# A gated hybrid decoder block on eight cores: the core's own 64 tokens taken out of the first FFN's big product and worked between its tiles

## The chip, the cores and the metric

One Trainium2 chip, eight cores in two dies of four. All cores run the same program on different tokens. The metric is the device time of the slowest core in microseconds. TensorE's clock has two levels here, 1.2 and 2.4 GHz; the profile gives the granted share of 2.4.

## What is computed

```python
h = concatenate([meta (16 tokens), x (512 tokens)])           # 528 x 1024
h = h + 0.5 * swiglu(rmsnorm(h, norm_ffn1), gate, up, down)   # first FFN, 2816 wide
u = rmsnorm(h, norm_mix)
gq, gk, gv, gr, glr, dq, dk, dv, iq, ik, iw, ga, gb = split(u @ w_in)
y_a = gla_mixer(gq, gk, gv, gr, glr)        # gated linear attention, 4 heads
y_b = dsa_mixer(dq, dk, dv, iq, ik, iw)     # the 128 best keys of each token, then softmax
merged = sigmoid(ga) * (y_a @ w_up_a) + sigmoid(gb) * (y_b @ w_up_b)
h = h + merged @ w_out
h = h + 0.5 * swiglu(rmsnorm(h, norm_ffn2), gate2, up2, down2)
out = rmsnorm(h, norm_final)[16:]
```

## The kernel before

Core c puts out 64 tokens ("own"). It computes the first FFN and the keys for a window of 528 tokens that ends with its own (`NT`; the own are the last 64, from column `OWN0` = 464 on), and everything else for the own 64 alone. Nothing is exchanged between cores.

**The big product** is the first FFN over 528 tokens, with features on the partitions. `STREAM` lists its 92 weight tiles: in six parts (`PARTS`, 3 3 4 4 4 4 hidden tiles) first the part's gate and up tiles, then eight down tiles with k = 3 or 4. Then come `misc` and `gk` 0 to 3 (index keys, low-rank gate, GLA keys). Weights and activations are each split into a high and a low fp32r half, and a product is three matmuls (`chunk_mm`). 528 columns don't fit a PSUM bank of 512, so each is issued as two of 264, in a pair of banks (`PAIR`, three pairs in turn). SP streams the tile into `raw` (three slots), ScalarE makes `wh` (`hi`), GpSimd makes `wl` (`lo`); VectorE and ScalarE evacuate.

**The own products** have 64 stationary columns of plain f32 and are issued in pairs, one for each half of PSUM's partitions (`own_mm`, `own_part`, `own_product`). Their weights come in loads of 2 MB (`LOADS`, DRAM `w_own`) into a ring of five slots, into which SP writes load n once the load that held the slot is used (`BEFORE`, `ring_free`); when large tiles are dead, five more regions serve as slots (`LATE`). SP issues strictly in order: five loads in four pieces each during the big product, the other 35 after it, up to `fd5` of the second FFN.

After the big product TensorE does misc, gk, with `iq`, `gq`, `dq`, `gr` in between; VectorE searches the best keys (`top_round`, 16 rounds). Then key-query products (`key_query`), transposes of u, four tiles of logits with `ga`, `gb` in between, the GLA rows, softmax, the weighted sums (`weighted`), `dv`, `ub`, `wo` and the second FFN (`ffn_up`, then `fd0` to `fd5`).

Of the kernel before, what the change touches and what calls it, by code (L numbers as in the profile page):

```python
# [60 lines left out]
CONSTS = 4  # L61
GATE_BANKS = (4, 5, 7)
# [21 lines left out]
for _n in PARTS:  # L84
    for _ft in range(_f, _f + _n):
# [13 lines left out]
LOADS = (["iq", "gq", "dq0", "dq1", "wk0", "wk1", "gr0", "gr1", "ga0", "ga1", "gb0", "gb1", "gv0", "gv1",  # L99
          "ua0", "ua1", "dv0", "dv1", "ub0", "ub1", "wo0", "wo1"]  # L100
         + [f"f{c}{w}{i}" for c in range(len(FF_CHUNKS)) for w in "gu" for i in range(2)]
         + [f"fd{i}" for i in range(6)])
RING = 5
RCOLS = 4096
LOAD = {name: s for s, name in enumerate(LOADS)}
EARLY = RING
PIECES = 4
EARLY_EVERY, EARLY_FROM = 2, 8

LATE = {"gla": LOAD["dv1"], "bias": LOAD["ub0"], "rows": LOAD["ub1"], "tokens": LOAD["f0u0"],  # L110
        "values": LOAD["fd5"]}

SLOT, BEFORE = [], []
for _s in range(len(LOADS)):
    _late = [n for n, first in LATE.items() if first == _s]
    if _late:
        _b, _slot = _late[0], _late[0]
    elif _s < RING:
        _b, _slot = None, _s
    else:  # L120
        _b = min(set(range(_s)) - set(BEFORE))
        _slot = SLOT[_b]
    BEFORE.append(_b)
    SLOT.append(_slot)


def load_cols(name):

    if name[0] == "f" and name[1] in "012":
        return 4 * 2 * FF_CHUNKS[int(name[1])][1]  # L130
    return 2048 if name == "fd5" else RCOLS


def build(nc, io):
    ctx = ExitStack()
    with ctx:
# [4 lines left out]
        arena_bytes = 212800  # L141
# [65 lines left out]
        t1 = [put(f"t1{i}", [P, NT]) for i in range(2)]  # L207
        prm = region(H0 + 4 * (TILES + 2) * NT)("prm", [P, TILES + 2, 3 * STACK])
# [29 lines left out]
        put = region(R2, B0)  # L238
# [20 lines left out]
        ukeep = put("ukeep", [P, KT // 2, OWN])  # L259
        put = region(Z0, S0)  # L260
        strip = put("strip", [P, TILES, NT])
        put = region(S0)
        oneh = put("oneh", [BUCKETS, LINE])
        relb = put("relb", [BUCKETS, AH])
        line = put("line", [AH, LINE])
# [5 lines left out]
        mz = region(S0 + 4 * NT)("mz", [P, NT], F32R)  # L271
        zh = region(W0)("zh", [P, NT], F32R)
        iqT = region(W0)("iqT", [IDH, IH // 2, P])
        iqtok = t1[0][:, 0:BANK // 2]
        gqtok = wlr[:, 0:BANK // 2]
        put = region(R2, R2 + 4 * NL * GH * OWN)
        yatok, yaT, scratch = (put(n, [P, BANK]) for n in ("yatok", "yaT", "scratch"))
        mtok, mT, otok = yatok, yaT, scratch
        h2tok, h3tok, gfinal, outtok = ybtok, mtok, ga, gr

        masks = region(4 * RCOLS * (RING - 1))("masks", [P, NL + 1, OWN])

# [27 lines left out]
        for n, start, end in (("bias", P1, arena_bytes), ("rows", H0, A0), ("gla", C0, P0), ("tokens", A1, R1),  # L310
                              ("values", G0, R2)):
            late[n] = region(start, end)(f"late_{n}", [P, min(RCOLS, (end - start) // 4)])

        def ring_at(name):
# [4 lines left out]
        names = """consts consts2 biases w_hi w_lo w_used evac x_hi x_lo squared squared_p ss_acc ss_sum rms_ok  # L319
            rstd_ok eps_ok lvl_cast ones_ok anew zh_ok wz_ok mz_ok ukeep_ok um_ok prm_ok ul_ok prm_in pl_ok gnorm_in  # L320
            sig gated gated2 act_hi act_lo line_mm line_ok line_st strip_in uown_g uown_ok u_ok hown_ok iw_mm iw_ok
            z_mm zb_ok iq_ev iqt_mm iqT_ok s_mm s_relu s_acc sum_mm tk tkm mask_ok gq_ev gqt_mm qo_ok softp_ok g_ok
            b_ok bl_ok ek_ok ke_ok bo_ok lvl_d lvl_e lvl_x qe_e qe_ok lv_mm lv_ok az_ok dq_ev dqt_mm dqT_ok wk_mm
            qa_ok qkt_mm qk_ok gate_ev gate_ok ut_mm ut_ok lg_first lg_mm lg_ok lm_ok p_ok ri_ok pn_ok ap_mm ap_ok
            pt_mm pt_ok zt_mm zt_ok gn_sq gn_rms gn_rstd ya_ok yat_mm yaT_ok yb_ev ybt_mm ybT_ok ub_mm wo_mm m_mul
            m_ok mt_mm mT_ok o_ev ot_mm h2_ok h2_sq x2_ok rms2_mm rms2_ok rstd2_ok f_sig f_t f_act ft_mm ft_ok
            ring_used fd_mm htok_mm h2tok_ok gfinal_in h3_ok h3_sq fin_mm fin_rms fin_rstd out_ok out_st ko_ok""".split()
# [9 lines left out]
        late_free = {"bias": (s["lm_ok"], TILES), "gla": (s["lg_first"], 1), "rows": (s["pt_mm"], TILES + 2),  # L337
                     "tokens": (s["zt_mm"], 2 * KT), "values": (s["ring_used"], plain.index("gv1") + 1)}

# [4 lines left out]
        def loaded(name):  # L344

            n = LOAD[name]
            return ring_in[SLOT[n]], 16 * sum(PIECES if i < EARLY else 1 for i in range(n + 1) if SLOT[i] == SLOT[n])

# [4 lines left out]
        def _(sp):  # L353
# [1222 lines left out]
```

## Time and profile before

| | |
|---|---|
| median of 3 runs | 724.49 us (720.91 to 747.34) |
| profiled execution, span of the slowest core | 717.4 us (cores 705.8 to 717.4) |
| busy: TensorE, VectorE, ScalarE, GpSimd | 680.6, 282.5, 206.8, 200.9 us |
| chain that ended last | TensorE 81%, DMA 10%, VectorE 5% |
| HBM read | 123.50 MB, 174 GB/s over the span |

A chain row gives start, duration and what the end waited on there. A row of the timeline gives start, duration, engine, line, operation and, in brackets, the idle time before it. PEld is the weight load. One f32 matmul leaves two records, an fp32r one a single record.

### The profile page before, as it was taken

The numbers are of one execution on the slowest core, as the hardware profiler recorded it, in microseconds if no ns is written. First come the engines' busy times: TensorE is split into PE (matmuls) and PEld (weight loads), VectorE is DVE, ScalarE is ACT, GpSimd is POOL, SyncE is SP. The second block draws the span as 40 slices with busy tenths as digits, with TensorE's granted clock in tenths as the row PEclk, the third lists the DMA queues.
The fourth block names the chain that finished last, engine by engine and source line by source line (L and its number), as shares of the span: only waits on it lengthen the run. The fifth ranks groups of instructions, "written<-read, shape, count | busy, mean of one in ns | idle before, by whom it ended". The sixth has DMA issues, their size and how long they took to land.

```text
span 717.4 us, 11229 instructions; the slowest of 8 cores (705.8 to 717.4 us)
## 1 busy us (share of the span) xinstructions
PE 680.6 (95%) x4955; PEld 571.4 (80%) x4955; DVE 282.5 (39%) x345; ACT 206.8 (29%) x314; POOL 200.9 (28%) x140
## 2 busy tenths in 40 slices
PE   6799699999999999999999989999999999999975
PEld 5799699999999999999999988753676854663343
DVE  3873144355316432653165696186343100020101
ACT  5332131322222222222222451305842430111110
POOL 3433252553354335433543451110080000000000
PEclk7899989999999999999999999999999999999999
DMA  8134843753372125212521250636990979599993
GB/s 244 65 108 115 215 152 94 236 177 115 73 257 90 56 59 165 87 45 70 167 74 46 73 189 6 235 121 230 333 375 5 351 259 344 181 341 337 343 351 160
DMA packets 25031, 124.50 MB, mean 174 GB/s; under 512 B 2880, under 2 KB 5696, under 8 KB 20504
## 3 DMA queue, kind: packets, MB, share of 16 engines
q1 hardware_dynamic: 23344, 121.14, 50.9%
q10 hardware_dynamic: 1640, 2.66, 1.3%
q8 instruction: 39, 0.64, 0.4%
q14 instruction: 8, 0.07, 0.0%
HBM read 123.50 MB, written 1.36 MB: 174 GB/s over the span
## 4 chain that ended last, share of the span: by engine, by line
PE 81%; DMA 10%; DVE 5%; ACT 2%; issue 1%; POOL 0%; SPq 0%; DVEq 0%; ACTq 0%
PE pb L741 52%; PE pb L763 7%; DMA ring<-in_w_own 6%; PE pb L1000 5%; PE pb L980 4%; DVE xl L1190 3%; DMA raw<-in_w_up 2%; DVE ssum L1202 2%; PE pb L1085 2%; DMA hT<-in_xT 1%; PE pb L901 1%; PE pb L1020 1%; PE pb L1062 1%; PE pb L1127 1%; PE pb L1170 1%; PE pb L755 1%
## 5 line engine op out<-in xcount | busy, mean ns | idle before, releaser
L413 POOL TENSOR_TENSOR wl<-raw,wh 128x1024 fp32r<-128x1024 f32 (+2 forms) x96 | 175.1, 1827 | 268.4 <-ACT wh L471 268.4
L741 PE MATMUL pb<-xh,wh 128*128 128x264 f32 x784 | 164.6, 292 | 15.7 <-DVE xl L1190 8.1
L741 PE MATMUL pb<-xl,wh 128*128 128x264 f32 x784 | 162.4, 289 | 0.0
L741 PE MATMUL pb<-xh,wl 128*128 128x264 f32 x784 | 161.8, 288 | 0.0
L471 ACT ACTIVATE wh<-raw 128x1024 fp32r<-128x1024 f32 (+2 forms) x97 | 80.6, 831 | 268.1 <-PE pb L741 239.2
L741 PEld LDWEIGHTS pb<-xh,wh 128*128 128x128 f32 x784 | 124.8, 192 | 18.8 <-issue 14.2
L741 PEld LDWEIGHTS pb<-xl,wh 128*128 128x128 f32 x784 | 124.3, 192 | 0.0
L741 PEld LDWEIGHTS pb<-xh,wl 128*128 128x128 f32 x784 | 123.8, 192 | 0.0
L741 PE MATMUL pb<-ah,wh 128*128 128x264 f32 x352 | 71.8, 285 | 0.0
L741 PE MATMUL pb<-ah,wl 128*128 128x264 f32 x352 | 71.6, 285 | 0.0
L741 PE MATMUL pb<-al,wh 128*128 128x264 f32 x352 | 71.6, 285 | 0.0
L1251 DVE SCALAR_TENSOR_TENSOR hT<-pb,hT 128x528 f32<-128x528 f32 x48 | 33.6, 706 | 71.7 <-PE pb L741 71.7
L741 PEld LDWEIGHTS pb<-ah,wh 128*128 128x128 f32 x352 | 54.8, 188 | 0.1
L741 PEld LDWEIGHTS pb<-al,wh 128*128 128x128 f32 x352 | 54.6, 188 | 0.0
L1230 DVE TENSOR_TENSOR g<-zg,sg 128x528 f32<-128x528 f32 x22 | 43.3, 1968 | 28.5 <-ACT sg L523 28.5
L741 PEld LDWEIGHTS pb<-ah,wl 128*128 128x128 f32 x352 | 54.5, 188 | 0.0
L1000 PE MATMUL pb<-pT,utok 128*128 128x256 f32 (+1 forms) x128 | 43.6, 485 | 0.0
L1239 DVE TENSOR_TENSOR al<-actf,ah 128x528 fp32r<-128x528 f32 x22 | 35.7, 1622 | 19.0 <-ACT ah L527 19.0
L1212 DVE TENSOR_TENSOR zg<-pb,rstd 128x528 f32<-128x528 f32 x22 | 15.6, 707 | 59.7 <-PE pb L741 59.7
L1000 PEld LDWEIGHTS pb<-pT,utok 128*128 128x128 f32 x128 | 23.7, 190 | 14.5 <-issue 12.7
L763 PE MATMUL pb<-ring,u 128*64 128x512 f32 (+1 forms) x176 | 32.5, 519 | 1.6 <-DMA ring<-in_w_own 1.6
L980 PE MATMUL pb<-u,qkT 128*128 128x264 f32 x128 | 29.6, 388 | 0.0
(251 smaller groups left out, 610.3 us busy)
## 6 DMA issues: line engine op xcount, KB each, us to landing
ring<-in_w_own SPq DMA_DIRECT2D x20, 2048.0 KB, 11.2
raw<-in_w_up SPq DMA_DIRECT2D x44, 512.0 KB, 3.7
ring<-in_w_own SPq DMA_DIRECT2D x20, 512.0 KB, 4.9
raw<-in_w_down SPq DMA_DIRECT2D x32, 256.0 KB, 2.8
late_gla<-in_w_own SPq DMA_DIRECT2D x3, 2048.0 KB, 15.3
late_bias<-in_w_own SPq DMA_DIRECT2D x3, 2048.0 KB, 18.7
late_rows<-in_w_own SPq DMA_DIRECT2D x3, 2048.0 KB, 18.9
ring<-in_w_own SPq DMA_DIRECT2D x3, 1536.0 KB, 22.4
```

Of the source, the lines that this page charges most:

```text
L413: pool.tensor_tensor(wl[:, g % SPLIT, 0:cols], raw[:, g % RAW, 0:cols], f(wh[:, g % SPLIT, 0:cols]), ALU.subtract).then_inc(s["w_lo"], 1)
L471: act.activation(wh[:, g % SPLIT, 0:cols], raw[:, g % RAW, 0:cols], ACT.Copy).then_inc(s["w_hi"], 1)
L741: mm = pe.matmul(pb[:, b + i, 0:HALF], w, x[:, k, i * HALF:(i + 1) * HALF], start=k == 0 and n == 0, stop=k == kts - 1 and n == 2)
L763: mm = pe.matmul(pb[g * OWN:(g + 1) * OWN, bank, 0:n], x(k0 + k), ring_at(name)[:, c:c + n], start=k0 + k == 0, stop=k0 + k == KT - 1)
L980: mm = pe.matmul(pb[:, 2 * (t % 2) + i, 0:HALF], qkT[:, k, t * P:(t + 1) * P], u[:, k, i * HALF:(i + 1) * HALF], start=k == 0, stop=k == K ...
L1000: mm = pe.matmul(pb[:, bank, 0:n_out], utok[0:n, c - 1, m * P:(m + 1) * P], pT[0:n, c - 1, cols], start=False, stop=c == len(CHUNKS) - 1)
L1085: mm = pe.matmul(pb[g * OWN:(g + 1) * OWN, bank, 0:PART], x[:, k * OWN:(k + 1) * OWN], ring_at(pair[k // 4])[:, o:o + PART], start=i == 0, ...
L1190: dve.scalar_tensor_tensor(out=xl[:, m, :], in0=hT[:, m, :], scalar=col(gain, m), in1=f(xh[:, m, :]), op0=ALU.mult, op1=ALU.subtract).then ...
L1212: dve.tensor_tensor(two(dst), wide(PAIR[g]), two(rstd[:, :]), ALU.mult).then_inc(s["evac"], 1)
L1230: dve.tensor_tensor(g2[:, :], zg[:, :], sg[:, :], ALU.mult).then_inc(s["gated"], 1)
L1239: dve.tensor_tensor(al[:, k, :], actf[:, :], f(ah[:, k, :]), ALU.subtract).then_inc(s["act_lo"], 1)
L1251: dve.scalar_tensor_tensor(out=two(hT[:, m, :]), in0=wide(PAIR[g]), scalar=0.5, in1=two(hT[:, m, :]), op0=ALU.mult, op1=ALU.add).then_inc( ...
```

## The change

- The own 64 tokens get a first FFN of their own, with the tokens stationary in plain f32, as in the second FFN: twelve gate/up loads (`a0g0` to `a2u1`) and six down loads (`ad0` to `ad5`).
- The big product runs over the other 464 columns in one bank, one matmul in place of two (`main_mm`). misc and gk still have 528 columns (`keys_mm`).
- The projections `iq`, `gq`, `dq`, `gr`, `ga`, `gb` follow the own FFN. All 28 loads (`BESIDE`) with the transposes between them are `UNITS`, hung behind tiles of the big product by a rule (`OWN_AT`: the first after 120 matmuls, one every 62, the last four behind the last tile); `beside(unit)` is what each engine does there.
- The ring has four slots; the 28 loads come in 112 pieces between the streamed tiles. The loads behind them keep their use but are issued in a new order (`LAST_LOADS`).
- Small ones: squares at the start are all ScalarE's; seven constants come from SP ahead of the fourth tile; the first norm's sum is taken after tile 2; h is kept by token (`h1tok`), so the transposes after `wo` are other ones.

```diff
-PAIR = [(0, 2, 6)[(_g - G_MISC - 1) % 3] if _g < G_MISC + 3 else (0, 2)[_g - G_MISC - 3] for _g in range(G_END)]
+def bank_of(g):
+    return (0, 1, 2, 5, 6)[g] if g < 5 else (g - 5) % 3
...
-RING = 5
+BESIDE = ffn_loads("a") + ["iq", "gq", "dq0", "dq1", "gr0", "gr1", "ga0", "ga1", "gb0", "gb1"]
+LOADS = (BESIDE + ["wk0", "wk1", "gv0", "gv1", "ua0", "ua1", "dv0", "dv1", "ub0", "ub1", "wo0", "wo1"]
+         + ffn_loads("f"))
+RING = 4
...
+FIRST_UNIT, UNIT_EVERY, AHEAD, FILLERS = 120, 62, 130, 4
...
+LAST_LOADS = ["ua0", "ua1", "dv0", "dv1", "ub0", "f2g0", "ub1", "fd5", "wo0", "wo1"]
+LAST_LOADS += [_n for _n in ffn_loads("f") if _n not in LAST_LOADS]
...
             for g in range(RAW, G_END):
                 stream(g)
...
+                for n, i in PIECE_AT[g]:
+                    own(BESIDE[n], i, PIECES)
...
-            def chunk_mm(g, kts, x_high, x_low, come=None, ks=None):
+            def main_mm(g, kts, x_high, x_low, come=None, ks=None):
...
-                        for i in range(2):
-                            mm = pe.matmul(pb[:, b + i, 0:HALF], w, x[:, k, i * HALF:(i + 1) * HALF],
-                                           start=k == 0 and n == 0, stop=k == kts - 1 and n == 2)
+                        mm = pe.matmul(pb[:, b, 0:OWN0], w, x[:, k, 0:OWN0], start=k == 0 and n == 0,
+                                       stop=k == kts - 1 and n == 2)
...
+                elif unit[0:2] == "ad":
...
+                    for k in range(4 * i, min(4 * i + 4, FT)):
+                        for g in range(2):
+                            o = (k - 4 * i) * D + g * BANK
+                            mm = pe.matmul(pb[g * OWN:(g + 1) * OWN, 5, :], actT1[:, F_ORDER[k], :],
+                                           ring_at(unit)[:, o:o + BANK], start=k == 0, stop=k == FT - 1)
+                    mm.then_inc(s["ring_used"], 1)
+                elif unit[0] == "a":
...
+                    own_part(bank, unit, lambda k: x1T[:, k, :], FF_CHUNKS[c][1], i)
...
-                    own_product(GATE_BANKS[1 + t], (("ga0", "ga1"), ("gb0",))[t], uo, BANK)
```

Three places in the order of instructions. On TensorE, the product's tile of before (`wh` and `wl` are the weights' halves, `xh` and `xl` the activations'):

```order
L741 MATMUL pb<-xh,wh 128x264 x2
L741 MATMUL pb<-xl,wh 128x264 x2
L741 MATMUL pb<-xh,wl 128x264 x2
L749 MATMUL pb<-ssum,mean 128x264 x2
L741 MATMUL pb<-xh,wh 128x264 x2
```

and of the change, at its fifth tile, where the first load of the own FFN follows (`x1T` are the own tokens):

```order
L837 MATMUL pb<-xh,wl 128x464
L987 MATMUL pb<-oneh,relb 8x512
L988 MATMUL pb<-oneh,relb 8x80
L873 MATMUL pb<-ring,x1T 64x512 x8
L837 MATMUL pb<-xh,wh 128x464
L837 MATMUL pb<-xl,wh 128x464
```

Two matmuls became one of 464 columns, and eight matmuls of 512 columns came between two tiles. On TensorE, from the projections to the logits of before (L763 with `u` are `dq`, `gr`, `ga`, `gb0`; L901 the key-query products, L928 transposes of u, L980 the logits):

```order
L763 MATMUL pb<-ring,u 64x512 x16
L755 MATMUL pb<-ident,wlr 128x128 x2
L763 MATMUL pb<-ring,u 64x512 x8
L755 MATMUL pb<-ident,dqtok 128x128 x4
L763 MATMUL pb<-ring,u 64x512 x8
L901 MATMUL pb<-ring,dqT 64x512 x4
...
L928 MATMUL pb<-ident,um 96x128 x8
L980 MATMUL pb<-u,qkT 128x264 x16
L763 MATMUL pb<-ring,u 64x512 x16
L980 MATMUL pb<-u,qkT 128x264 x16
L763 MATMUL pb<-ring,u 64x512 x8
```

and of the change (from the end of the big product; L873 are `ga0` to `gb1`, L853 misc and gk, L1148 the logits):

```order
L837 MATMUL pb<-ah,wl 128x464
L873 MATMUL pb<-ring,uown 64x512 x32
L853 MATMUL pb<-xh,wh 128x264 x2
...
L1005 MATMUL pb<-mz,wz 128x264 x2
L1070 MATMUL pb<-ring,dqT 64x512 x4
...
L1098 MATMUL pb<-ident,um 96x128 x8
L1148 MATMUL pb<-u,qkT 128x264 x48
```

The gates' products moved from between the logits to ahead of misc, and nothing stands between the logits' tiles. On SP, the last loads of before, from the first that waits for the weighted sums (`late_tokens`):

```order
L375 DMA late_tokens<-in_w_own 128x4096
L375 DMA ring<-in_w_own 128x4096
L375 DMA late_gla<-in_w_own 128x4096
L375 DMA late_bias<-in_w_own 128x4096
L375 DMA late_rows<-in_w_own 128x4096
L375 DMA ring<-in_w_own 128x4096
L375 DMA ring<-in_w_own 128x3072 x3
L375 DMA late_tokens<-in_w_own 128x3072
```

and of the change:

```order
L452 DMA late_tokens<-in_w_own 128x4096
L452 DMA late_gla<-in_w_own 128x4096
L452 DMA late_bias<-in_w_own 128x4096
L452 DMA ring<-in_w_own 128x4096 x4
L452 DMA late_tokens<-in_w_own 128x4096
L452 DMA late_gla<-in_w_own 128x3072
L452 DMA late_bias<-in_w_own 128x3072
L452 DMA ring<-in_w_own 128x3072
```

Behind both pieces stand five loads of 128x4096 for `fd0` to `fd4`; the waiting load was `f0u0` (eleven of 128x4096 and four of 128x3072 from it on) and is now `f0g0` (thirteen and three).

## Rows read from the trace of the kernel before

**Rows 1.** First line of the page; then stretches: busy per engine, clock, DMA share, GB/s.
```profile
span 717.4 us, 11229 instructions; the slowest of 8 cores (705.8 to 717.4 us)
...
30.00:421.00 391.00, 380.78 (x3075) 379.15 (x3076) 177.99 (x175) 109.57 (x151) 158.20 (x90) 0.99 0.39 117
...
507.00:539.90 32.90, 31.96 (x145) 20.69 (x144) 13.84 (x18) 18.28 (x18) 16.21 (x29) 1.00 0.94 339
...
618.00:673.00 55.00, 54.87 (x454) 29.67 (x450) 6.91 (x15) 7.48 (x15) 0.00 (x0) 1.00 0.97 325
```
**Rows 2.** The chain that ended last, in order of time: start, us, what.
```profile
91.42 315.76 PE pb L741 x2568
...
489.16 1.72 PE pb L901 x8
...
501.80 4.76 PE pb L928 x40
506.56 7.12 PE pb L980 x32
513.68 7.02 PE pb L763 x32
...
617.76 7.16 PE pb L1062 x128
...
672.48 34.27 DMA ring<-in_w_own
706.79 5.42 PE pb L1170 x48
```
**Rows 3.** Timeline of TensorE, end of the big product: start, us, line.
```profile
403.84 0.40 PE L741 MATMUL pb<-ah,wl 128*128 128x264 f32 x2
...
421.44 0.41 PE L741 MATMUL pb<-ah,wl 128*128 128x264 f32 x2
421.68 0.41 PE L741 MATMUL pb<-xh,wh 128*128 128x264 f32 x2
```
**Rows 4.** Timeline of weight loads in the weighted sums of 512 columns.
```profile
603.59 0.19 PEld L1000 LDWEIGHTS pb<-pT,utok 128*128 128x128 f32 x1 [0.24 <-issue]
...
606.16 0.19 PEld L996 LDWEIGHTS pb<-pT,utok 96*128 96x128 f32 x1 [0.24 <-issue]
606.59 0.42 PEld L1000 LDWEIGHTS pb<-pT,utok 128*128 128x128 f32 x2 [0.24 <-issue]
...
609.83 0.19 PEld L996 LDWEIGHTS pb<-pT,utok 96*128 96x128 f32 x1 [0.24 <-issue]
```
**Rows 5.** Timeline of ScalarE: start of the product, then behind the transposes of u.
```profile
39.43 0.65 ACT L523 ACTIVATE sg<-zg 128x528 f32<-128x528 f32 x1 [2.96 <-DVE zg L1212]
39.98 1.04 ACT L471 ACTIVATE wh<-raw 128x1024 fp32r<-128x1024 f32 x1
...
507.11 2.03 ACT L606 ACTIVATE softp<-zb 128x2112 f32<-128x2112 f32 x1
...
557.44 1.28 ACT L614 ACT_TABLE_LOAD   x1
558.74 0.60 ACT L614 ACTIVATE gb<-pb 128x512 f32<-128x512 f32 x1
```
**Rows 6.** Timeline of GpSimd: the end of the GLA levels.
```profile
539.24 0.52 POOL L458 TENSOR_TENSOR X<-X,ko 128x128 f32<-128x128 f32 x1
```
**Rows 7.** Waits of TensorE by line waited for: us, times, longest.
```profile
PE pb L741 <- DVE xl L1190: 8.1, 3, 5.1
PE pb L741 <- POOL wl L413: 7.4, 1, 7.4
PE pb L749 <- DVE ssum L1202: 4.3, 1, 4.3
```
**Rows 8.** DMA issues of SP: first by line (KB each), then two of the timeline.
```profile
ring<-in_w_own SPq DMA_DIRECT2D x20, 2048.0 KB, 11.2
...
617.79 0.33 SPq L375 DMA_DIRECT2D late_tokens<-in_w_own  x1
```

More of the change, by code:

```diff
@@ L93 @@
 RAW, SPLIT = 3, 3
-PAIR = [(0, 2, 6)[(_g - G_MISC - 1) % 3] if _g < G_MISC + 3 else (0, 2)[_g - G_MISC - 3] for _g in range(G_END)]
+def bank_of(g):
+    return (0, 1, 2, 5, 6)[g] if g < 5 else (g - 5) % 3
+PAIR = {G_MISC: 0, G_MISC + 1: 2, G_MISC + 2: 6, G_MISC + 3: 2, G_MISC + 4: 6}
+F_ORDER = [g * (FT // 2) + j for j in range(FT // 2) for g in range(2)]
 FF_CHUNKS = ((0, 512), (512, 512), (1024, 384))
[L99 to L102, printed above, removed]
@@ L110 @@
-LATE = {"gla": LOAD["dv1"], "bias": LOAD["ub0"], "rows": LOAD["ub1"], "tokens": LOAD["f0u0"],
-        "values": LOAD["fd5"]}
+UNITS = []
+for _n in BESIDE:
+    UNITS.append(_n)
+    UNITS += {"a1g1": ["t0"], "a2g1": ["t1"], "ad1": ["t2"], "ad5": ["ht", "norm"], "iq": ["iqt"], "gq": ["gqt"],
+              "dq1": ["dqt"]}.get(_n, [])
+EVICTED = [e for _u in UNITS for e in {
+    "a0g1": ["sig0"], "a1g1": ["sig1"], "a2g1": ["sig2"], "t0": ["actT0"], "t1": ["actT1"], "t2": ["actT2"], "ht": ["sqo"],
+    "norm": ["xho", "rmo"], "iq": ["iqtok"], "iqt": ["iqT"], "gq": ["gqtok"], "gqt": ["qo"], "dq1": ["dqtok"],
+    "dqt": ["dqT"], "gr1": ["gr"], "ga1": ["ga"], "gb1": ["gb"]}.get(_u, [])]
@@ new lines, with ticks, place_of @@
+TURNED = [_u for _u in UNITS if _u in ("t0", "t1", "t2", "ht", "norm", "iqt", "gqt", "dqt")]
+def ticks(g):
+    return 24 if STREAM[g][0] != "down" else 3 * STREAM[g][3]
+AT = [sum(ticks(n) for n in range(g)) for g in range(G_END)]
+FIRST_UNIT, UNIT_EVERY, AHEAD, FILLERS = 120, 62, 130, 4
+def place_of(n):
+    return FIRST_UNIT + UNIT_EVERY * n
+OWN_AT = {g: [] for g in range(G_MISC)}
+_n, _g = -1, 0
+for _u in UNITS:
+    if _u in LOAD:
+        _n += 1
+        _at = place_of(_n) if _n < len(BESIDE) - FILLERS else AT[G_MISC]
+    else:
+        _at += UNIT_EVERY // 3
+    while _g < G_MISC - 1 and AT[_g + 1] < _at:
+        _g += 1
+    OWN_AT[_g].append(_u)
@@ new lines, with load_cols @@
+PIECE_AT = {g: [] for g in range(G_END)}
+_g = RAW
+for _p in range(PIECES * len(BESIDE)):
+    while _g < G_MISC - 1 and AT[_g] < place_of(_p / PIECES) - AHEAD:
+        _g += 1
+    PIECE_AT[_g].append(divmod(_p, PIECES))
+LATE = {"gla": LOAD["dv0"], "bias": LOAD["dv1"], "tokens": LOAD["f0g0"], "rows": LOAD["f2g0"], "values": LOAD["fd5"]}
+def load_cols(name):
+    if name[0] in "fa" and name[1] in "012":
+        return 4 * 2 * FF_CHUNKS[int(name[1])][1]
+    return 2048 if name in ("fd5", "ad5") else RCOLS
@@ L113 @@
+SMALL = {"rows": 3744, "values": 2048}
 SLOT, BEFORE = [], []
@@ L190, in build @@
+        line = put("line", [AH, LINE])
+        put = region(O2, H0)
+        t1 = [put(f"t1{i}", [P, NT]) for i in range(2)]
+        put = region(H0)
+        hT = put("hT", [P, KT, OWN0])
+        A0 = H0 + 4 * (TILES + 2) * (NT + 3 * STACK)
+        put = region(A0)
         xh = put("xh", [P, KT, NT], F32R)
@@ L309, in build @@
         late = {}
-        for n, start, end in (("bias", P1, arena_bytes), ("rows", H0, A0), ("gla", C0, P0), ("tokens", A1, R1),
+        for n, start, end in (("bias", P1, arena_bytes), ("rows", H0, A0), ("gla", C0, B0), ("tokens", A1, R1),
                               ("values", G0, R2)):
@@ L532, in _ @@
                     square(1, m)
+                for unit in OWN_AT[g]:
+                    beside(unit)
             act.wait_ge(s["act_lo"], FT)
@@ L826, in _ @@
[L826 to L833 removed]
             def index_scores(n):
[L836 removed]
+                b = 4 * (n % 2)
                 if n == 0:
[L838 to L839 removed]
+                    pe.wait_ge(s["evac"], G_MISC + 1)
@@ L1309, in _ @@
             normed(kT[3][:, :], G_MISC + 4)
-            for r in range(3, ROUNDS):
+            for r in range(6, ROUNDS):
                 top_round(r)
```

762 lines of the change are left out of this document (434 added, 328 removed).

## Prediction

> **What bounds the kernel now.** I read the stretches first, then the chain, then the timelines where the change cuts in. From 30 to 421 us TensorE is busy 380.8 of 391.0 us while HBM gives 117 GB/s [rows 1]: the big product is bound by TensorE's stream of matmuls, and the chain runs through it unbroken for 315.76 us [rows 2]. The product's last tile ends at E = 421.68, where misc begins [rows 3]; the key-query products begin at K = 489.16, and `dv` at T = 617.76, when the last weighted sum is done [rows 2]. At T SP issues `f0u0` (`late_tokens`), which had waited for those sums [rows 8]. From there on the DMA is full (0.97 busy, 325 GB/s [rows 1]) and the chain ends in a load: issued 672.48, landed 34.27 us later at 706.75, then 5.42 us for `fd4` and the last norm [rows 2]. So there are three pieces: TensorE up to K, a chain through several engines from K to T, and the loads from T to the end. The change touches all three.
>
> **The product's pitch.** In its last tiles the starts 403.84 and 421.44 lie 72 pairs apart [rows 3]: 17.60 / 144 = 0.1222 us per matmul of 264 columns, where 264 columns at 2.4 GHz are 0.110. What 464 columns take no row shows. Lower bound: six f32 records from 603.59 to 606.16 take 0.428 each [rows 4] for two passes over 512 columns (0.4267), so a stream can run with only some 0.002 on top; that gives 0.195. Upper bound: one round of the weighted sums, 606.16 to 609.83, is 3.67 us for eight such records and one fp32r matmul of 512 columns [rows 4]; the latter so takes 3.67 - 8 x 0.428 = 0.243, and by columns 0.220 for 464. That row is nearest to 464, although it may hold a cost of changing between f32 and fp32r. The pitch of 264, taken by columns, gives 0.2148. I take 0.215: both fp32r rows lie 11% or more above their columns, and the f32 rows do not. Counted in matmuls of 464 columns the product has 44 gate and up tiles of 24, 16 down tiles of 9 and 32 of 12, which is 1584; before, each was two: 3168 x 0.1222 = 387.1 us becomes 1584 x 0.2148 = 340.2. **Saved: 46.9** (38 to 78 by the bounds).
>
> The Trainium skill, page "TensorE: Matmul & The Clock Gate", section "Back-to-back issue gap", puts the gap of warm matmuls at their columns over 2.4 GHz and about 2.5 ns more. Here that would be 0.1125 for 264 columns, and the row shows 0.1222, so the trace does not agree for these matmuls; for 464 it would be 0.196, and the sum below would be lower by 30 us.
>
> **What comes between its tiles.** Two loads of 512 columns (16 matmuls) take 7.02 us [rows 2], 3.51 each. The own FFN is eight such loads (28.1), four of 384 columns (by columns 10.5) and five and a half down loads (19.3): 57.9. Its 15 transposes at 4.76 / 40 = 0.119 [rows 2] are 1.8, the own norm's 16 records at no more than that 1.9. This work is new: before, the 64 columns rode in the same matmuls. `iq`, `gq`, `dq`, `gr` (six loads, 21.1) and their transposes (1.4) move in from behind E. Together **84.1** before E. While they run, VectorE (178 of 391 us busy), ScalarE and GpSimd [rows 1] have room. One wait I add: `iq` follows the own norm by one tile of twelve matmuls (2.6 us), and in that time ScalarE's root with its table load and three VectorE steps must be through; with `gqt` behind `gq` some 3 us.
>
> **The start.** The wait of 4.3 us for the first norm's sum [rows 7] goes, since tile 2 now runs first. But the fifth tile's `wh` stands in ScalarE's queue behind the first sigmoid (39.43, then 39.98 [rows 5]), which needs the norm, and so TensorE waits there instead. I count 1.5 gained. The wait of 7.4 for GpSimd [rows 7], behind a late weight tile, I leave as it is.
>
> E' = 421.7 - 46.9 + 84.1 + 3 - 1.5 = **460.4**.
>
> **E to K** (67.5 us before). What stays: five tiles of 48 matmuls at 0.1222 (29.3), four index scores and their sum at four records of 0.2225 each (7.12 / 32 [rows 2]; 4.5), the low-rank gates, norm and iw (2.5). `ga` and `gb` come ahead of misc: four loads, 14.0. They cover VectorE's lag behind the last down tiles, the 8.1 us of waiting for `xl` [rows 7]. New waits: VectorE now makes eight parts of u between the scores, and gk 2 needs gk 0 out of its banks; gk 3's end needs a key evacuated behind six top rounds: 2.5. Sum 52.8, so K' = **513.2**. The cover of `ga` and `gb` hangs on their loads: ga1's second half, gb0 and gb1, 5.2 MB, are issued with six tiles to go (some 18 us with `gr1`) and need 16 at the 339 GB/s of [rows 1]. If they came late, it would cost up to 7.
>
> **K to T** (128.6). `ga`, `gb0` and `gb1` go, 14 us of TensorE, yet nearly nothing is gained: the logits' third tile waits for a chain from the end of u's transposes (506.56) over three functions of softplus (from 507.11 [rows 5]), the scans, the decays and GpSimd's levels (ended 539.76 [rows 6]), after which the GLA rows run. None of this gets shorter. The products filled it; now TensorE stands idle in it, some 7 us before the third tile and 4 before the GLA rows. Only `gb`'s sigmoid with its table load goes from the chain (557.44 to 559.34 [rows 5]): 1.9. T' = 513.2 + 128.6 - 1.9 = **639.9**.
>
> **T to the end** (99.6). The loads behind T were eleven of 2048 KB and four of 1536 ([rows 8] has the size, the order of SP above the count): 29.4 MB in the 89.0 us to 706.75, 330 MB/ms. Now they are thirteen and three, 32.0 MB: **96.9**. Moving `f2g0` ahead of T has put `f0g0` and `f0g1` behind it. The slots free themselves in time (`f0g1` after `dv0`, 3.6 us behind T, and so on), so DMA has no hole, and TensorE, with 55 us from T to the last wait, is hidden. Then 10.6 as before: end 639.9 + 96.9 + 10.6 = **747.4**, against the profiled 717.4. The runs shown lie above their profile's span (lowest 720.91, median 724.49); I add 5 and say **752**.
>
> **Rivals.**
> 1. *The 464 columns run clean*, at 0.195. For it: f32 streams do [rows 4]; the 264 columns may suffer because the next weight load takes as long as they do, and 464 would hide it. Against: the 512-column row, which hides it too and still takes 0.243. It gives 752 - 1584 x 0.0198 = 721: about no change. Every 0.01 us of pitch is 15.8 us, and below 0.204 the kernel is not slower by over 2%.
> 2. *A fixed cost per matmul*: 0.0122 on top of 464 / 2.4, 0.2055. It gives 737. Against: 512 columns would be 0.2255 by it.
> 3. *The stream of tiles starves.* The 28 loads double the bytes beside the product: 117 GB/s over 391 us are 45.7 MB, to which 55.6 MB of loads less the 10.5 of the five early ones come, 91 MB in 430 us or 211 GB/s, and three-deep tiles with k = 3 pass in 1.9 us each. For it: one late tile already costs 7.4 [rows 7]. Against: 339 GB/s are to be had. At 3 us for each of five parts 767.
> 4. *The tail is not bound by bytes but by TensorE*: then the 7.9 us more are not paid and it gives 744; the load chain of [rows 2] speaks against it. Only together with rival 1 would it be faster than before, 713.
>
> **How the numbers follow.** A measurement of this kernel tells about 2% from no change (710 to 739 around 724.5). Chances: forecast 0.55 (own range 742 to 764), rival 1 0.25, rival 2 0.10, rival 3 0.06, rival 4 0.04. Range 718 to 766: it takes in the clean pitch with an error of 3 below. Slower: 0.06 of rival 3, 0.52 of the forecast, 0.04 of rival 2, 0.02 of rival 4: 0.64. Within 2%: 0.22 of rival 1, 0.06 of rival 2, 0.01 of rival 4, 0.03 of the forecast: 0.32. Faster: 0.03 of rival 1, 0.01 of rival 4: 0.04.
>
> **What the new profile would show.** The matmuls of L837 start 0.215 apart where nothing stands between; the units of L873 take 3.5 us per load; misc begins near 460, the key-query products near 513, `dv` near 640. TensorE has two gaps in the logits, and the chain crosses ACT, DVE and POOL there. The last load lands 97 us behind `dv`'s start. It is wrong above all if the starts lie 0.20 or less apart; next, if waits for `raw` appear in the product, or TensorE waits for `ga1` or `gb` ahead of misc.

## The result, and the profile after

The changed kernel takes 760.16 us in the median (756.83 to 766.42), the kernel before 723.52: a ratio of 1.051 (1.048 to 1.055). The prediction was 752, slower. The profiled execution has a span of 757.4 us against 747.4 predicted and 717.4 before. So the direction is right; the 10 us on top of the span are explained below, and they are the remainder of misses with both signs. In some executions of any of these kernels one die has a lower clock; ratios leave these out, where most of a kernel's executions were such its fastest is given, and where all were (`a_gb`) places in the trace of the cores that did not have it.

| us from the span's start | before | predicted | after (slowest core) |
|---|---|---|---|
| end of the big product (E) | 421.7 | 460.4 | 456.5 |
| misc starts | 421.7 | 474.4 | 473.6 |
| key-query products (K) | 489.2 | 513.2 | 518.6 |
| `dv`, last weighted sum done (T) | 617.8 | 639.9 | 645.2 |
| last load landed | 706.75 | 736.8 | 745.6 |
| end | 717.4 | 747.4 | 757.4 |

TensorE at the end of the product, from the timeline (start, duration, engine, line, operation), beside [rows 3]:

```profile
440.04 0.38 PE L837 MATMUL pb<-ah,wh 128*128 128x464 f32 x1
...
444.89 0.37 PE L837 MATMUL pb<-ah,wl 128*128 128x464 f32 x1
445.19 3.65 PE L873 MATMUL pb<-ring,uown 128*64 128x512 f32 x16
448.78 0.48 PE L837 MATMUL pb<-ah,wh 128*128 128x464 f32 x1
449.10 0.37 PE L837 MATMUL pb<-al,wh 128*128 128x464 f32 x1
...
456.25 0.37 PE L837 MATMUL pb<-ah,wl 128*128 128x464 f32 x1
456.56 13.95 PE L873 MATMUL pb<-ring,uown 128*64 128x512 f32 x64
473.55 0.81 PE L853 MATMUL pb<-xh,wh 128*128 128x264 f32 x2 [3.04 <-DVE hT L1453]
474.15 0.64 PE L853 MATMUL pb<-xl,wh 128*128 128x264 f32 x2
```

The first and the third of these starts are 23 matmuls of 464 columns apart: 4.85 / 23 = 0.211 us each. The unit behind them (the matmuls of one load) begins 0.30 after the last matmul, not 0.21, and the second matmul behind the unit 0.32 after the first; the unit itself takes 3.59 from start to start, where 3.47 is its price alone (`pitch`, below). A change from fp32r to f32 and back so costs 0.3 here. The four loads `ga0` to `gb1` take 13.95 us, as said (14.0). Then TensorE stands for 3.04 us, and the pairs of misc that follow take 0.44 to 0.60 us in place of 0.24: from 473.54 to 476.95 us the granted clock is 0.50, the level of 1.2 GHz.

The chain of waits (start, duration, what the end waited on), beside [rows 2]:

```profile
16.68 19.62 DMA raw<-in_w_up
...
75.49 22.18 DMA raw<-in_w_up
...
473.55 7.62 PE pb L853 x48
...
500.46 0.72 DVE kT L1362
...
501.22 4.54 PE pb L853 x24
...
676.89 23.79 DMA late_tokens<-in_w_own
...
700.73 8.84 PE pb L873 x48
...
709.59 36.03 DMA late_gla<-in_w_own
...
745.66 6.56 PE pb L1319 x48
```

Two streamed tiles now land 19.6 and 22.2 us after their issue (before: one, 16.95), and the tail is in the loads twice: TensorE waits for `f1u1` at 700 and for `fd4` at 745. What TensorE waited for (us in total, times, longest), beside [rows 7]:

```profile
PE pb L837 <- POOL wl L485: 11.6, 3, 5.1
PE pb L1148 <- DVE pr L1552: 7.3, 1, 7.3
PE pb L837 <- DVE xl L1339: 4.1, 2, 2.3
PE pb L853 <- DVE hT L1453: 3.0, 1, 3.0
PE pb L853 <- DVE kT L1362: 2.2, 1, 2.2
PE pb L1155 <- DVE pT L1546: 2.1, 1, 2.1
PE pb L1109 <- issue: 2.1, 1, 2.1
```

And by stretches (busy us of TensorE, its weight loads, VectorE, ScalarE, GpSimd; granted clock; DMA's busy share; GB/s), beside [rows 1]:

```profile
101.00:460.00 359.00, 357.86 (x1717) 272.38 (x1719) 147.78 (x156) 95.05 (x138) 131.23 (x75) 1.00 0.62 195
...
473.50:518.56 45.06, 41.97 (x275) 37.77 (x275) 29.80 (x44) 12.70 (x19) 7.60 (x5) 0.92 0.65 223
518.56:645.16 126.60, 114.93 (x572) 73.83 (x574) 40.05 (x85) 47.47 (x87) 16.94 (x32) 0.97 0.44 154
645.16:745.60 100.44, 83.71 (x603) 43.44 (x603) 7.70 (x15) 10.66 (x22) 0.00 (x0) 0.95 0.96 322
```

The product is TensorE's, 99.7% busy from 101 to 460 us; from K to T it now idles 11.7 us, where it idled 1.6; the tail is bytes, with the DMA 0.96 busy.

### The profile page after: what moved, and what is told of

The parts are those of the page before. It is cut to its first block, busy times and chain, and to the rows that moved or that the text cites. A ratio compares the mean times of both kernels' runs of the same rounds, so it can differ in the third digit from the quotient of the medians.

```text
span 757.4 us, 8719 instructions; the slowest of 8 cores (743.4 to 757.4 us)
## 1 busy us (share of the span) xinstructions
PE 701.0 (93%) x3636; PEld 501.1 (66%) x3636; DVE 274.1 (36%) x354; ACT 206.9 (27%) x331; POOL 192.1 (25%) x134
## 4 chain that ended last, share of the span: by engine, by line
PE 74%; DMA 15%; ACT 4%; DVE 2%; SPq 2%; issue 1%; POOL 1%; DVEq 0%; ACTq 0%
PE pb L837 39%; PE pb L873 10%; DMA raw<-in_w_up 6%; PE pb L1159 5%; DMA late_gla<-in_w_own 5%; PE pb L853 4%; DMA late_tokens<-in_w_own 3%; PE pb L939 3%; PE pb L1148 2%; DMA raw<-in_w_all 2%; PE pb L1242 2%; PE pb L1070 1%; SPq L452 1%; PE pb L1179 1%; PE pb L1219 1%
## 5 line engine op out<-in xcount | busy, mean ns | idle before, releaser
L837 PE MATMUL pb<-xh,wh 128*128 128x464 f32 x352 | 135.7, 385 | 15.7 <-POOL wl L485 11.6
L837 PE MATMUL pb<-xh,wl 128*128 128x464 f32 x352 | 133.4, 379 | 0.0
L837 PE MATMUL pb<-xl,wh 128*128 128x464 f32 x352 | 133.1, 378 | 0.0
L837 PEld LDWEIGHTS pb<-xh,wh 128*128 128x128 f32 x352 | 67.4, 192 | 36.3 <-issue 20.6
L837 PEld LDWEIGHTS pb<-xh,wl 128*128 128x128 f32 x352 | 67.5, 192 | 8.6
L837 PEld LDWEIGHTS pb<-xl,wh 128*128 128x128 f32 x352 | 67.5, 192 | 7.9
L837 PE MATMUL pb<-ah,wh 128*128 128x464 f32 x176 | 66.9, 380 | 0.0
L837 PE MATMUL pb<-ah,wl 128*128 128x464 f32 x176 | 65.6, 373 | 0.0
L837 PE MATMUL pb<-al,wh 128*128 128x464 f32 x176 | 65.5, 372 | 0.0
L873 PE MATMUL pb<-ring,x1T 128*64 128x512 f32 (+1 forms) x192 | 40.4, 563 | 0.0
L837 PEld LDWEIGHTS pb<-ah,wh 128*128 128x128 f32 x176 | 33.0, 188 | 10.6 <-issue 6.6
L1148 PE MATMUL pb<-u,qkT 128*128 128x264 f32 x128 | 31.6, 408 | 7.3 <-DVE pr L1552 7.3
L873 PE MATMUL pb<-ring,uown 128*64 128x512 f32 (+1 forms) x192 | 35.9, 525 | 0.4 <-DVE uown L1400 0.4
L1148 PEld LDWEIGHTS pb<-u,qkT 128*128 128x128 f32 x128 | 25.5, 202 | 13.1 <-DVE pr L1552 7.8
```

The costliest lines, as they stand in the source:

```text
L837: mm = pe.matmul(pb[:, b, 0:OWN0], w, x[:, k, 0:OWN0], start=k == 0 and n == 0, stop=k == kts - 1 and n == 2)
L873: mm = pe.matmul(pb[g * OWN:(g + 1) * OWN, bank, 0:n], x(k0 + k), ring_at(name)[:, c:c + n], start=k0 + k == 0, stop=k0 + k == KT - 1)
L1148: mm = pe.matmul(pb[:, 2 * (t % 2) + i, 0:HALF], qkT[:, k, t * P:(t + 1) * P], u[:, k, i * HALF:(i + 1) * HALF], start=k == 0, stop=k == K ...
```

## Experiments

The waits for streamed tiles differ by several microseconds from core to core (4.0 to 11.6 us for `wl` on cores 6 and 0 of the changed kernel). So times are given, but conclusions rest on places in the trace of the same core.

**What a matmul of so many columns takes.** A small kernel with nothing but rows of 72 fp32r matmuls of one width, then f32 units alone and in alternation.

> Computes nothing of the block; only rows of fp32r matmuls (24 to a bank, weights changing with each) of 512, 464, 384, 264, 232 and 128 columns, then units of 16 f32 records alone and units alternating with 24 matmuls of 464 and of 264 columns. Fixed cost and a slower column (fitted to the kernels' 0.1222 at 264 and 0.2111 at 464): 0.0049 us + 0.444 ns a column, so 512 takes 0.232, 384 0.175, 232 0.108. The prediction's theory, in proportion to columns: 512 takes 0.237, 464 0.215, 384 0.178, 232 0.107. A fixed 0.0122 on top of clean columns: 512 takes 0.2255, 464 0.2055, 232 0.109. Changing kinds: if it costs some 0.1 us each way, an alternating unit takes 3.6 us and 0.2 more, one behind the other 3.5 to 3.6 only.

The first and the last start of three widths, from its timeline:

```profile
41.55 0.58 PE L56 MATMUL pb<-xr,w 128*128 128x464 f32 x2
56.46 0.55 PE L56 MATMUL pb<-xr,w 128*128 128x464 f32 x2
...
69.18 0.52 PE L56 MATMUL pb<-xr,w 128*128 128x264 f32 x3
77.70 0.51 PE L56 MATMUL pb<-xr,w 128*128 128x264 f32 x3
77.82 0.49 PE L56 MATMUL pb<-xr,w 128*128 128x232 f32 x3
85.75 0.56 PE L56 MATMUL pb<-xr,w 128*128 128x232 f32 x4
```

Each pair of rows is 71 matmuls apart: 0.2100 for 464, 0.1200 for 264, 0.1117 for 232; read from the starts in the same way, 0.1737 for 384 and 0.111 for 128 columns (512: 0.227). From 264 to 464 this is in proportion, 0.452 to 0.455 ns a column; there the prediction's rule was right, its constant (0.463, from the kernel's own 264) 2% high. At 512 it is not: 0.443 ns a column, and of the three theories the fixed 0.0122 (0.2255) comes nearest, which is 0.0045 low at 464. Between 232 and 264 columns a floor of 0.112 begins (where the two rules cross, some 245 columns, is an estimate), which none of the three theories had. The share of the weight loads does not say what makes it: they are busy without a break in a stretch of the 264s, but also beside the 384s, far above the floor, and 1.77 of 2.00 us beside the 464s:

```profile
44.00:46.00 2.00, 2.00 (x12) 1.77 (x11) 0.00 (x0) 0.00 (x0) 0.00 (x0) 1.00 0.00 0
...
58.00:68.00 10.00, 10.00 (x60) 10.00 (x59) 0.00 (x0) 0.00 (x0) 0.00 (x0) 1.00 0.00 0
...
72.00:74.00 2.00, 2.00 (x19) 2.00 (x19) 0.00 (x0) 0.00 (x0) 0.00 (x0) 1.00 0.00 0
```

The Trainium skill, page "TensorE: Matmul & The Clock Gate", section "LDWEIGHTS (loading the stationary operand)", gives a weight load's time as its columns over 1.2 GHz, 0.107 us for 128. The floor of 0.112 lies 0.005 above that, so a weight load for each matmul is its likely cause; the loads' own records last 0.19 in every width and overlap one another, so the trace does not show it. Units and the product in alternation:

```profile
93.94 13.95 PE L64 MATMUL pb<-ring,x 128*64 128x512 f32 x64
107.83 5.31 PE L56 MATMUL pb<-xr,w 128*128 128x464 f32 x24
113.06 3.65 PE L64 MATMUL pb<-ring,x 128*64 128x512 f32 x16
116.65 5.29 PE L56 MATMUL pb<-xr,w 128*128 128x464 f32 x24
121.87 3.65 PE L64 MATMUL pb<-ring,x 128*64 128x512 f32 x16
```

Alone a unit takes 13.89 / 4 = 3.47. One period, 113.06 to 121.87, is 8.81; 24 x 0.2100 and 3.47 are 8.51. So each unit set between tiles costs 0.3 us that neither kind has in a row of its own.

**The saving alone.** The kernel before, its product over two matmuls of 232 columns; the own tokens' first FFN is left out (not shown: eight small matmuls at the start that write each bank's unused columns once).

```diff
+                            c = HALF if g >= G_MISC else OWN0 // 2
-                            mm = pe.matmul(pb[:, b + i, 0:HALF], w, x[:, k, i * HALF:(i + 1) * HALF],
+                            mm = pe.matmul(pb[:, b + i, 0:c], w, x[:, k, i * HALF:i * HALF + c],
```

> The kernel before, its big product over 464 columns only (two matmuls of 232 in place of two of 264); the own 64 tokens' first FFN is left out and 64 columns of h stay what they are. This is the change's saving alone. By the fitted pitch (0.108 for 232) 45.0 us of the product go, by columns 46.9, by a fixed cost of 0.0122 a matmul 42.2. Theory: the product is bound by TensorE and everything behind it shifts whole, so 723.5 - 45 = 679 and the profiled span 672. Rival: the same streamed tiles and early loads must now pass in less time and give part of it back; then 685 to 695.

Measured 695.3 us: 28 gained, not 45. The time falls at the edge of the rival's range, but not by its mechanism: on the mean of the eight cores the waits for `wl` grew from 3.6 to 5.6 us only. The chain runs unbroken through the product:

```profile
136.11 246.28 PE pb L742 x2184
```

246.28 / 2184 = 0.1128 a matmul, the floor (0.1119 on the seven other cores). 3168 x (0.1222 - 0.1128) = 29.8 us, and all of it but 2 comes out at the end. So of the 52.7 us that the change saves in matmuls (3168 x 0.1222 less 1584 x 0.2111), 30 come from taking 64 columns out of the pairs and 23 from then issuing one matmul in place of two. The columns alone could not give more, since pairs of 232 stand on the floor.

**The own FFN's price.** The changed kernel with three of four contraction steps of its gate/up loads, and all but one of each down load, left out; the loads stay.

```diff
+                    if name[0] == "a" and name[1] in "012" and k0 + k not in (0, KT - 1):
+                        continue
...
+                        if k != 4 * i + (i == 5):
+                            continue
```

> The changed kernel, in which the own first FFN's matmuls are thinned: of each gate/up load one of four contraction steps is multiplied, of the six down loads one step each; all loads, transposes, evacuations and tiles stay. This prices the own FFN's matmuls. By the measured 3.59 us of a 512 column load and 2.73 of a 384 column one, 29.7 + 14.4 = 44 us of TensorE go: 760 - 44 = 716, if TensorE's stream bounds the product. Rival: the 28 loads and the tiles (91 MB) then have 44 us less and the stream of tiles starves: 5 to 20 us come back as waits for raw tiles or loads, 721 to 736.

718.6 us, 41.5 less. On core 0 `ga0` starts at 415.88 in place of 456.56: 40.7, and `dv` 40.1 earlier. The first theory (44 us) holds within 4 us; the stream of tiles does not starve, though HBM now reads 223 GB/s over the span (211 in the changed kernel).

**The tail.** Four loads behind T fetch half their bytes.

```diff
+                if name in ("f0u1", "f1g0", "f1g1", "f1u0"):
+                    cols = cols // 2
```

> The changed kernel, in which the four loads f0u1, f1g0, f1g1, f1u0 of the second FFN fetch half of their bytes (the other half is multiplied with what lay in the slot): 4.2 MB less of the 32.0 behind the last weighted sum. If the end is bound by bytes (330 GB/s), the last load lands 12.7 us earlier: 760 - 12.5 = 747.5. If TensorE bounded the tail: unchanged, 758 to 760.

742.7 us, 17.5 less. On cores 0, 3 and 6 the stretch from T to the end takes 96.6, 97.8 and 97.0 us against 112.2, 110.8 and 108.7: 13.4 in the mean for 4.2 MB, where 12.7 was said. The rest of the 17.5 is an earlier T (645.2 to 643.1 on the slowest cores) and what varies between runs. TensorE's work is the same, so the tail is bound by bytes, at about 315 MB/ms.

**The late tiles.** First the kernel before, its bias strip made in four transfers instead of one.

```diff
-                if g == 9:
+                if g in (9, 14, 19, 24):
+                    hd = 2 * (g - 9) // 5
                     act.wait_ge(s["line_st"], 16)
...
+                    act.dma_start(bias_strip.ap()[hd * OWN:(hd + 2) * OWN, :].rearrange("(h q) n -> h q n", q=OWN),
+                                  bass.AP(bias_line, hd * LINE + OWN - 1, [[LINE, 2], [-1, OWN], [1, NT]]))\
```

> The kernel before; the DRAM-to-DRAM transfer that makes the bias strip (one of 1056 KB behind tile 9) goes in four of 264 KB behind tiles 9, 14, 19 and 24. Theory: that one transfer holds up the streamed tile that landed 16.95 us late, and the 7.4 us for which TensorE waited for it go: 723.5 - 7 = 716.5, no wait for wl of over 2 us near 90 us. Rival: the five ring loads' pieces, or the other cores, hold the tile up: then the wait stays, 722 to 725. (Between: part of it comes back in the four places, 719 to 721.)

The ratio to the kernel before is 0.993 (0.989 to 0.998). On core 3 the wait near 91 us, 7.43 of [rows 7], is gone (its waits for `wl` are 1.4 in all), on core 1 one of 7.0; between 83 and 92 us seven of the eight cores waited, now none over 0.93. It is a little faster than both kernels. Then the same in the changed kernel, with every piece of a ring load 8.4 us later:

```diff
-FIRST_UNIT, UNIT_EVERY, AHEAD, FILLERS = 120, 62, 130, 4
+FIRST_UNIT, UNIT_EVERY, AHEAD, FILLERS = 120, 62, 90, 4
```

> The changed kernel with the bias strip in four transfers as well, and every piece of a ring load 40 matmuls (8.4 us) later in the stream, so that tile 4 is not behind six pieces. Theory: the raw tiles' waits (11.6 us for wl on the slowest core, 5.3 at 34 us and 4.3 at 97 us) are these two collisions; they fall to some 3 us: 760 - 8 = 752. Rival: the stream is short of bandwidth whatever the order (280 GB/s in the first 40 us on each core), and the waits turn up elsewhere: 757 to 761; if loads now come late, TensorE waits for ring in L873 and it is over 761.

764.5 us: no gain. The strip's waits fell on core 0 (2.6 and 3.9 to 1.3 and 0.5), but one of 3.0 came at 153 us, and on core 4 one of 6.5 stands at 89 us with the strip in four: in the changed kernel something else holds tiles up there too, and no run shows what. TensorE's waits on core 0:

```profile
PE pb L839 <- POOL wl L485: 8.5, 4, 3.7
PE pb L875 <- DMA ring<-in_w_own: 7.0, 3, 3.4
PE pb L855 <- DVE hT L1455: 4.9, 1, 4.9
```

Of the 7.0 us for `ring` only 0.97 lie ahead of misc (at 467.6 us, in the last four loads; on three of the eight cores there are such waits, up to 2.4 in all), the rest in the second FFN, where the changed kernel waits too. The 4.9 are the wait ahead of misc, 3.04 in the changed kernel: with a lead of 90 matmuls thirteen pieces and not ten are issued right ahead of misc's tile, which lands 18.2 us after its issue, not 15.0. So this lead is too short. And the wait near 40 us stays, at 3.66 us, with tile 4's landing no longer the last: it is the fifth tile behind the first sigmoid, as the prediction has it. The same was seen from the other side in the kernel before, with the strip in four and the first norm's sum taken after tile 2:

```diff
-                    norm_sum(0)
                 elif g > 1:
                     chunk_mm(g, KT, xh, xl)
+                if g == 2:
+                    norm_sum(0)
```

> The kernel before with the bias strip in four transfers, and the first norm's sum taken after tile 2 as the changed kernel has it. Strip: 7 us as measured in the trace of b_strip4 (7.4 of waiting became 0.9), ratio 0.993 in time there. Norm: the 4.3 us of waiting for ssum go, but the fifth tile then waits for wl behind the first sigmoid, some 3 us: 1 to 1.5 us. Together 723 - 8 = 715, ratio 0.99. Rival: the second edit gives nothing, ratio as b_strip4.

The fastest execution was 718.1 beside 721.7 for the kernel before and, on another chip, 716.1 beside 718.9 for the strip alone: the second edit gives nothing that these times show. On each of cores 0 to 3 the 4.3 us for `ssum` became

```profile
PE pb L743 <- DVE zg L1215: 5.0, 1, 5.0
```

The wait has moved whole to the next tile that needs its bank.

**The gap in the logits.** `gb0` and `gb1` go back between the second and third tile of logits. Their loads move behind `wk1`, and two loads are left between the product and misc. In the first version the products stand behind the wait for the third tile's bank.

```diff
                 if t >= 2:
                     pe.wait_ge(s["lg_ok"], t - 1)
+                if t == 2:
+                    pe.wait_ge(s["ut_ok"], 2 * len(CHUNKS))
+                    for i in range(2):
+                        own_part(7, f"gb{i}", lambda k: u[:, k, OWN0:NT], BANK, i)
```

> The changed kernel with gb0 and gb1 put back between the second and the third tile of logits (their loads follow wk1, their sigmoid stands behind the level products' exponential). Theory: they fill the 7.3 us in which TensorE waits there for the logits' buffers, and misc starts 7 us earlier since its tile is streamed behind four pieces fewer and the norm needs no more cover than ga: key-query products 7 us earlier, dv 7 us earlier, 760 - 7 = 753. Rival: the first 14 us behind the product are needed as cover: TensorE waits 5 to 7 us more ahead of misc, and the time stays at 759 to 761.

Its median, 764.0 us, tells little. By the trace misc starts 9.4, 11.6 and 5.7 us earlier (cores 0, 3, 6), and K to T takes 133.2, 132.1 and 132.0 in place of 126.6, 126.2 and 127.9: gained ahead, half or more given back. The second version stands ahead of the wait (and in bank 4):

> As a_gb, but gb0 and gb1 stand ahead of the wait for the third tile's bank; in a_gb they stood behind it, and the trace still showed 7.3 us of waiting, now ahead of gb. Theory: the 7.0 us of gb fill that wait; behind the product the misc tile starts 7 us earlier; dv starts 10 us earlier than in the changed kernel on the same core (645 to 635 on core 0) and 6 earlier than in a_gb; end near 745 of span. Rival: the wait moves with gb (the chain behind it starts only after the u transposes and something else in it is late): then dv starts where it does in a_gb.

Its fastest execution took 747.5 us. `dv` starts at 638.3, 632.5 and 628.4: 6.9, 10.1 and 6.3 earlier than in the changed kernel (10 was said for core 0). The two rows of the timeline, here and in the changed kernel (the idle time in brackets):

```profile
548.33 7.39 PE L1152 MATMUL pb<-u,qkT 128*128 128x264 f32 x32 [0.33 <-DVE pr L1556]
560.06 2.77 PE L1108 MATMUL pb<-X 128*64 128x32 f32 x48 [4.34 <-issue]
```

```profile
557.77 9.60 PE L1148 MATMUL pb<-u,qkT 128*128 128x264 f32 x32 [7.34 <-DVE pr L1552]
569.47 1.59 PE L1109 MATMUL pb<-X 128*64 128x32 f32 x48 [2.10 <-issue]
```

The 7.3 are filled; with them go the 2.2 us that the third tile lost at half clock. But nothing of this shortens K to T, which takes 129.0, 128.4 and 129.5 us, some 2 more than in the changed kernel. The GLA rows start 33.5 us behind the first tile of logits in the kernel before, 33.0 to 33.5 in the changed one and 33.4 to 33.5 here, and later only in `a_gb` (38.3 to 38.6), where `gb` held up the third tile: their chain sets the time. They now wait 4.3, and behind that idle time run at a granted clock of 0.57, 5.5 us in place of 3.3. So the whole gain comes from ahead of misc, where TensorE works two loads less; in the gap they cost some 2 us.

**Together.** Late pieces, strip and the first version of `gb`:

> Both edits to the changed kernel together. If the two are independent and both theories hold, 760 - 8 - 7 = 745, still slower than before by 3%: what is left over is the own FFN's price and the 32 MB behind dv. If the rivals hold, 757 to 761.

756.0 us in the median, ratio 1.045 (1.032 to 1.059): 11 above what the two theories gave, with 132 to 133 us from K to T as in `a_gb`. With the second version, and the pieces left alone:

> As a_gb2 with the bias strip's transfer in four parts; the pieces of the ring loads stay where the changed kernel has them. Theory: the wait for wl near 97 us (2.6 + 3.9 on core 0) goes, the one of 3.7 near 40 us stays, since it is the fifth tile behind the first sigmoid and not its landing: 10 + 4 us less than the changed kernel, ratio to before near 1.03. It cannot reach the kernel before: the own FFN's price and the 32 MB behind dv stay.

748.3 us, ratio 1.037 (1.032 to 1.041), near the 1.03 said; but the second version of `gb` alone gives as much (747.5), so the strip's 4 us are not seen here.

**Fewer changes of kind.** Each unit behind the same tile as its partner.

```diff
-        _at = place_of(_n) if _n < len(BESIDE) - FILLERS else AT[G_MISC]
+        _at = place_of(_n | 1) if _n < len(BESIDE) - FILLERS else AT[G_MISC]
```

> The changed kernel with each load's unit moved behind the same tile as its partner's (a0g0 with a0g1 and so on): 12 changes between the product's fp32r matmuls and a unit's f32 ones go, each there and back. By the small kernel of matmuls alone a unit between two rows of 464 columns costs 0.3 us more than its records; so ga0's start, the end of the product, comes 12 x 0.3 = 3.6 us earlier than in the changed kernel on the same core. Rival: the units in pairs make the stream of tiles later and give it back as waits for wl.

752.1 us, ratio 1.042 (1.030 to 1.054). The product ends 3.8, 7.8 and 2.3 us earlier on cores 0, 3 and 6. With the waits for `wl` and `xl` taken out (15.2, 11.6, 11.3 here, 15.7, 15.0, 8.7 there) that is 3.3, 4.4 and 4.9, where 3.6 was expected: the change of kind has a price in the kernel too. A single place shows it without the waits (core 0; starts of the last matmul before two units and of the second behind them):

```profile
437.65 0.37 PE L837 MATMUL pb<-ah,wl 128*128 128x464 f32 x1
437.96 7.09 PE L873 MATMUL pb<-ring,uown 128*64 128x512 f32 x32
...
445.30 0.37 PE L837 MATMUL pb<-al,wh 128*128 128x464 f32 x1
```

That is 7.65 us for two units, 7.23 without the two pitches of 0.211; the same with one unit is 449.10 - 444.89 = 4.21 in the changed kernel, 3.79 without them. Two units apart cost 7.58, so each place saved gives 0.35.

## Why the prediction was right in sign and 8 us short

- **The product's pitch** (0.2148, saved 46.9): 0.211, saved 52.7. The proportion to columns was right between 264 and 464, rival 1 (clean, 0.195) and rival 2 (0.2055) were wrong there. The constant came from the kernel's 264s. The upper bound, the fp32r matmul of a weighted sum at 0.243, lies 0.016 above the 0.227 that 512 columns take in a row of their own; whether a change between kinds makes these 0.016, no run shows. The Trainium skill's page "TensorE: Matmul & The Clock Gate", section "Back-to-back issue gap", gives columns over 2.4 GHz and 2.5 ns more as the gap of an isolated warm matmul, which the prediction took for a stream's; for 464 columns that would be 0.196, an estimate. The trace does not agree for this stream, and the 15 ns between are 24 us in this kernel. A pitch at which the kernel would be slower by 2% follows from 739 us as 0.2148 - 13 / 1584 = 0.207, where the prediction has 0.204.
- **What comes between** (84.1 and 3 of waits): some 4.6 more. The prices of the loads held (3.47 to 3.6 us against 3.51; `a_thin`), the waits for `uown` and `gqtok` were 0.4 and 0.5 us, not 3. What the step lacked is the change of kind, 0.3 us at each of 31 places; it had no term. A load of 512 columns takes 3.78 us out of the product's stream, where 3.51 was put down.
- **The start and the late tile** (-1.5, and 7.4 left as it is): the wait for the sum did turn into one for the fifth tile, 3.66 us on five cores and 5.1 on the slowest, where the tile landed late as well; with the strip's the waits for `wl` came to 11.6 there. Pitch, units and waits together put the product's end at 456.5, 3.9 earlier than said.
- **Ahead of misc**: `ga` and `gb` were there in time, so the loads were not the trouble. But misc's own tile was issued behind their pieces, at 451.19, and landed 15.0 us later; its `wh` stands ahead of the `xh` in ScalarE's queue, so the norm came late and TensorE waited 3.04 us. The prediction had looked at the loads of the fillers only, not at the tile behind them. Of the 3.9 us 3.1 were given back here (473.6, said 474.4). ScalarE there:

```profile
466.23 1.06 ACT L535 ACTIVATE wh<-raw 128x1024 fp32r<-128x1024 f32 x1 [16.74 <-DMA raw<-in_w_all]
467.19 0.67 ACT L538 ACTIVATE xh<-hT,vecs 128x464 fp32r<-128x464 f32 x1
```

- **E to K** (52.8, of which 38.8 behind the fillers): 45.0, the step that missed most. The sum took each stage at full clock. Behind the idle 3.04 and behind the 2.2 for `kT` seven pairs each ran at 1.2 GHz, 3.0 us in all; the waits for `kT` and `zb` were 3.0, not 2.5; the other 2.7 I put to the changes of kind between index scores, gates and tiles, which no run took apart. The sum also rests on a misreading: it takes the 8.1 us for `xl` of [rows 7] as waits that `ga` and `gb` would cover, but only the last of the three stands behind E, and the others (5.14 and 0.90) in the first 16 us:

```profile
11.89 0.78 PE L741 MATMUL pb<-xh,wh 128*128 128x264 f32 x2 [5.14 <-DVE xl L1190]
...
429.07 0.69 PE L741 MATMUL pb<-xh,wh 128*128 128x264 f32 x2 [2.09 <-DVE xl L1190]
```

From E to K the kernel before waited only 3.7 of its 67.5 us, so 41.3 of busy time stayed when 22.5 left, not the 36.3 that the prediction listed. 67.5 less 22.5 is 45.0, as measured, but partly by luck: it holds because the waits changed little (3.7 before, 3.1 after).

- **K to T** (126.7): 126.6. Both gaps appeared, at 7.3 and 2.1 us (said 7 and 4). The third tile lost 2.2 to the half clock, and the second gap is shorter by as much, so this cost nothing. Nothing got shorter though 14 us of products left, as said: the GLA rows come 33.0 to 33.5 us behind the first logits with or without them.
- **T to the end** (96.9 and 10.6): 100.4 and 11.8. That bytes bind it was right (`a_tail`, against rival 4). The rate was off: 32.0 MB in 100.4 us are 319 MB/ms, not 330, and `fd4` and the last norm took 6.56 us for 5.42, at a granted clock of 0.81 from 739 us on.
- Rival 3, starving: no; single tiles come late, but `a_thin` shows the stream carrying 10% more.
- From span to time I added 5; it was 2.0 in the profiled execution.

Pitch, units and waits up to E gave 3.9 back; 3.1 more ahead of misc, 6.2 from misc to K and 4.7 behind T outweigh them: that is the 10 us.

Where the 40 us went, from stage to stage: 51.9 up to misc (61.6 of new products and 36.5 moved in, less 52.7 saved; the other 6.5 are waits and changes of kind), -22.5 from misc to K, -2.0 to T though 14.0 had moved out, 12.6 behind T.

## What to carry to other kernels

Taking columns out of a matmul pays only down to a floor (here 0.112 us), and work set between tiles of another kind costs at each seam; take the price of a column and of a seam from rows of the same kind before you weigh one form against another. Work moved out of a gap does not shorten the chain that makes the gap: find out what it filled. Before you count a wait as saved, look up where in the time it stands, not only its total. Where loads are added to a strictly ordered queue, ask what is queued behind them: here the next streamed tile, and behind it the norm.

## What the runs showed of the hardware

- fp32r matmuls, each with its own weights: 0.227, 0.2100, 0.1737 and 0.1200 us for 512, 464, 384 and 264 columns, 0.112 and 0.111 for 232 and 128.
- 0.3 us for an f32 unit between fp32r rows, beyond both (8.81 against 8.51 in `pitch`, 0.35 for each place saved in `a_pair`).
- In the kernel before, a streamed tile landed 16.95 us after its issue beside one transfer within DRAM of 1056 KB in rows of 2112 bytes, and TensorE waited up to 7.4 us; with four of 264 KB, five tiles apart, it waited 0.93 at most there. In the changed kernel a wait of 6.5 us stood there on one core even so.
- Idle times of 2.24, 3.04, 3.90, 5.09 and 7.34 us of TensorE on core 0 of the changed kernel were followed by matmuls at 1.2 GHz (0.44 a pair of 264 in place of 0.24). Those of 0.3 to 0.8 us were not, but neither were 2.10, 2.12, 2.58 and 2.87 us: the idle time alone does not say it.
